# Decay-table products by quarters, key squares as tokens, values scaled on ScalarE

## What was changed

Key products are made in five pieces a head, laid out by 32-row quarters, so that `level` needs two products over all 128 partitions where it had eight over 32, beside the two for `Nc` and the one for `gbL`. The decay rows are loaded in five DMAs a tile where there were two, in the same order of columns. Squares of keys are taken on DVE from the staged key tokens and summed there, where ACT squared whole heads and TensorE summed them; the table rows come later in all programs. The multiplication of values with beta in the scan moves from DVE to ACT. Some steps change order.

```diff
+KK_PIECES = ((3, 0, 0, 4 * Q), (2, 0, 0, 2 * Q), (1, 2 * Q, 0, 2 * Q), (2, 3 * Q, 2 * Q, Q), (0, 3 * Q, 0, Q))
...
             def level_load(t):
...
-                for c in range(2):
-                    own = rows_of(c)
-                    sp.dma_start(gbA[t % 4][own], grow_d[t * 2 * H:(t + 1) * 2 * H, own].unsqueeze(0)
-                                 .broadcast_to([CH, 2 * H, CH])).then_inc(s[f"level_in{t % 4}"], 16)
+                rows = grow_d[t * 2 * H:(t + 1) * 2 * H, :]
+                for q, at, col, n in ((0, 0, 0, Q), (0, Q, 0, Q), (1, 0, 0, 2 * Q), (2, 0, Q, 2 * Q), (3, 0, 2 * Q, 2 * Q)):
+                    sp.dma_start(gbA[t % 4][Q * q:Q * q + Q, :, at:at + n], rows[:, col:col + n].unsqueeze(0)
+                                 .broadcast_to([Q, 2 * H, n])).then_inc(s[f"level_in{t % 4}"], 16)
...
             sp.wait_ge(s["grow_out"], 16)
+            sp.wait_ge(s["ssk_done"], TT_)
...
             def key_tokens(n):
...
                     act.wait_ge(s[f"tok_out{n % 2}"], 16 * (n // 2))
+                    act.wait_ge(s["ssk_done"], n - 1)
...
-            def key_squares(h):
...
-                A(sqK[h % 2][:], KV[:, H + h, :], ACT.Square).then_inc(s["keys_squared"], 1)
...
             def key_norms():
-                act.wait_ge(s["norm_sums"], H)
-                A(lnk[:].rearrange("p t h -> p h t"), norm_sums(), ACT.Ln, bias=biases[:, 0:1]).then_inc(s["g_act"], 1)
+                act.wait_ge(s["ssk_done"], TT_)
+                A(lnk[:], ssk[:], ACT.Ln, bias=biases[:, 0:1]).then_inc(s["g_act"], 1)
...
-            key_squares(0)
-            key_squares(1)
             centre(2)
...
             kv_tanh(3)
-            key_squares(2)
-            key_squares(3)
-            key_norms()
             key_tokens(0)
-            table_fields()
             key_tokens(1)
-            table_rows()
             centre(4)
...
             for n in range(4, TT_):
                 key_tokens(n)
+            key_norms()
+            table_fields()
+            table_rows()
             centre(5)
             high(unit_of(7))
             kv_tanh(5)
             level_exp(0)
             centre(6)
+            kv_tanh(6)
             level_exp(1)
-            kv_tanh(6)
             level_exp(2)
             centre(7)
...
+            def values(d, y):
+                b, t = dl[d], tile_of(d, y)
+                landed_at(act, "kv_in", d, y + 1)
+                seen(act, "y_val", d, y)
+                for h in range(H):
+                    last = A(b["vb"][:, h, :], b["kv"][:, H + h, :], ACT.Copy, scale=SC[:, t, d, BT + h:BT + h + 1])
+                done(last, "vb")
...
                     for d in range(2):
                         key_end(d, y)
+                        values(d, y)
...
+            def key_squares(n):
+                dve.wait_ge(s["tok_done"], n + 1)
+                V.tensor_tensor(sqst[n % 2][:], stage[n % 2][:], stage[n % 2][:], ALU.mult).then_inc(s["sq_tok"], 1)
+                dve.wait_ge(s["sq_tok"], n + 1)
+                V.tensor_reduce(ssk[:, n, :], sqst[n % 2][:], mybir.AxisListType.X, ALU.add).then_inc(s["ssk_done"], 1)
...
             def level(t):
...
-                for q in range(4):
+                decay = gbA[t % 4][:].rearrange("p (d h) n -> p d h n", d=2)
+                for d in range(2):
+                    V.tensor_tensor(AB[group_of(t, d)][:, :, lane_of(t, d)].rearrange("p n h -> p h n"),
+                                    heads(kk_bank(t))[:, :, 3 * Q:4 * Q], decay[:, d, :, Q:2 * Q], ALU.mult)
+                for q in (1, 3):
                     r = slice(Q * q, Q * q + Q)
-                    decay = lambda lo: gbA[t % 4][r, :, lo:lo + Q].rearrange("p (d h) n -> p d h n", d=2)
-                    for d in range(2):
-                        V.tensor_tensor(AB[group_of(t, d)][r, :, lane_of(t, d)].rearrange("p n h -> p h n"),
-                                        heads(kk_bank(t))[r, :, Q * q:Q * q + Q], decay(Q * (q % 2))[:, d], ALU.mult)
-                    if q % 2:
-                        lo = Q * (q - 1)
-                        V.tensor_tensor(Nc[r, t].rearrange("p (d h) n -> p d h n", d=2),
-                                        heads(kk_bank(t))[r, :, lo:lo + Q].unsqueeze(1).broadcast_to([Q, 2, H, Q]),
-                                        decay(0), ALU.mult)
+                    V.tensor_tensor(Nc[r, t].rearrange("p (d h) n -> p d h n", d=2),
+                                    heads(kk_bank(t))[r, :, 2 * Q:3 * Q].unsqueeze(1).broadcast_to([Q, 2, H, Q]),
+                                    decay[r, :, :, 0:Q], ALU.mult)
...
             low(unit_of(5))
             kv_silu(3)
+            key_squares(0)
+            key_squares(1)
+            kv_conv(4)
+            key_squares(2)
+            low(unit_of(6))
+            key_squares(3)
+            kv_silu(4)
+            for n in range(4, TT_):
+                key_squares(n)
             table_fields()
-            kv_conv(4)
-            low(unit_of(6))
-            kv_silu(4)
             kv_conv(5)
             low(unit_of(7))
             kv_silu(5)
             level(0)
             kv_conv(6)
+            kv_silu(6)
             level(1)
-            kv_silu(6)
+            level(2)
             kv_conv(7)
-            level(2)
             kv_silu(7)
...
             def pairs(t):
...
                 for h in range(H):
                     K = KV[:, H + h, t * P:t * P + P]
-                    last = M(ps[:, kk_bank(t), h * P:h * P + P], K, K, start=True, stop=True)
+                    for q, at, col, n in KK_PIECES:
+                        o = h * P + at
+                        last = M(ps[Q * q:Q * q + Q, kk_bank(t), o:o + n], K[:, Q * q:Q * q + Q], K[:, col:col + n],
+                                 start=True, stop=True)
...
-            beside = {(3, 0): table_turn, (3, 4): window_squares, (4, 4): table_sums, (5, 1): lambda: key_sums(0),
-                      (5, 2): lambda: key_sums(1), (5, 3): lambda: key_sums(2), (5, 4): lambda: key_sums(3), (6, 0): table_rows,
-                      (7, 2): lambda: pairs(0), (7, 5): lambda: pairs(1), (8, 2): lambda: pairs(2), (8, 6): lambda: pairs(3)}
+            beside = {(3, 0): table_turn, (3, 4): window_squares, (4, 4): table_sums, (7, 1): table_rows,
+                      (7, 4): lambda: pairs(0), (7, 6): lambda: pairs(1), (8, 2): lambda: pairs(2), (8, 6): lambda: pairs(3)}
```

More of the change, by code:

```diff
@@ L93, in constants @@
     m = {"ident": p == f, "ones": p >= 0, "UI": p <= f, "LI": p >= f, "US": p < f, "LS": p > f}
-    row, col = np.meshgrid(np.arange(P) % CH, np.arange(CH), indexing="ij")
-    below = np.where(row > col, 0.0, -BIG)
+    row, col = np.meshgrid(np.arange(P), np.arange(CH), indexing="ij")
+    below = np.where(np.where(col < Q, row // Q % 2 == 1, row % Q > col - Q), 0.0, -BIG)
     d32 = p // Q == f // Q
@@ L193, in build @@
     gwin = place("gwin", [TD, 2 * TQ])
+    ssk = place("ssk", [P, TT_, H])
     lnk = place("lnk", [P, TT_, H])
@@ L228, in build @@
     Nc = place("Nc", [P, TT_, 2 * H, Q], F32, NC_AT)
-    sqK = [place(f"sqK{k}", [P, T], F32, NC_AT + BLK * k) for k in range(2)]
     put = in_turn(NC_AT + 9216, blk(35))
-    put("abW_end", [P, H, 2 * P])
+    sqst = [put(f"sqst{k}", [P, H, P]) for k in range(2)]
     stage = [put(f"stage{k}", [P, H, P]) for k in range(2)]
@@ L303, in build @@
     low_d = nc.dram_tensor("low_d", (CH, TT_, 2 * H * CH), F32, kind="Internal").ap()
-    names = ("keys_squared norm_sums cst_in mat_in ones_in x_in0 x_in1 x_in2 x_in3 xw_in bias_set oz act_step sc_ready ada_used ada_second ada_third "
+    names = ("sq_tok ssk_done cst_in mat_in ones_in x_in0 x_in1 x_in2 x_in3 xw_in bias_set oz act_step sc_ready ada_used ada_second ada_third "
              "modrow_ready modps_ready mod_ready sq_ready sq_used sq_last st_done rstd_ready u_ready hH_ready hL_ready "
@@ L453, in tri_bank @@
         return bank_of(d)[1]
-    def norm_sums():
-        return ps[:, TAB_PS, 440:440 + H * TT_].rearrange("p (h t) -> p h t", h=H)
     def edge(k):
@@ L654, in level_sum @@
                 r = gbA[t % 4]
-                pool.wait_ge(s[f"level_in{t % 4}"], 32 * (t // 4 + 1))
+                pool.wait_ge(s[f"level_in{t % 4}"], 80 * (t // 4 + 1))
                 gp.tensor_tensor(r[:], r[:], per_head(cst[:, C_BELOW:C_BELOW + CH], 2 * H), ALU.add).then_inc(s["level_mask"], 1)
@@ L1463, in low_diagonal @@
                 last.then_inc(s["tx_diag"], 1)
[L1465 to L1469, removed]
             def window_weights():
@@ L1512, in _ @@
                     new_state(0, x)
-                if pre:
-                    for d in range(2):
-                        values(d, y)
                 if scan and x != LAST - 1:
```

## The computation

```python
def l2norm(x):
    return x * lax.rsqrt(jnp.sum(x * x, axis=-1, keepdims=True) + EPS)
...
kb = k * beta[..., None]
vb = v * beta[..., None]
a_mat = jnp.eye(CHUNK) + jnp.einsum('bhnid,bhnjd->bhnij', kb, k) * dec_strict
u_val = lax.linalg.triangular_solve(a_mat, vb, left_side=True, lower=True, unit_diagonal=True)
...
def step(s, inp):
    u_c, w_c, qk_c, qd_c, ke_c, dl_c = inp
    v_new = u_c - jnp.einsum('bhcd,bhde->bhce', w_c, s)
    o_c = jnp.einsum('bhcd,bhde->bhce', qd_c, s) + jnp.einsum('bhij,bhje->bhie', qk_c, v_new)
    s = s * dl_c + jnp.einsum('bhcd,bhce->bhde', ke_c, v_new)
    return s, o_c
```

## Baseline

| what | us |
|---|---|
| median of 3 runs | 614.19 |
| the profiled execution | 612.41 |
| its span | 610.6 |
| PE busy | 540.4 |
| DVE busy | 364.5 |
| ACT busy | 194.0 |
| POOL busy | 161.6 |

### Profiler output for the unedited kernel

The page is one execution under the profiler, slowest core; times in us unless marked ns, Lnnn a source line. Parts: engine busy times, 40 slices in busy tenths (PEclk is TensorE's granted clock), DMA queues, the critical chain, the costliest instruction groups (busy, mean ns, idle before and its releaser), DMA issues.

```text
span 610.6 us, 11411 instructions; the slowest of 8 cores (603.2 to 610.6 us)
## 1 busy us (share of the span) xinstructions
PE 540.4 (89%) x4558; PEld 494.4 (81%) x4558; DVE 364.5 (60%) x923; ACT 194.0 (32%) x407; POOL 161.6 (26%) x206
## 2 busy tenths in 40 slices
PE   0469999998996989799999998989869999999993
PEld 0248979998996979798788785759859999999993
DVE  2356752733376959943988876852357565665653
ACT  3554531735333332231344443342331000000003
POOL 0100002400362462698815989300000000000000
PEclk9979989998999899978999997876989999999998
DMA  8999120103633598763697786494435787877501
GB/s 238 322 297 298 54 69 1 34 35 88 193 77 104 144 274 303 213 211 102 165 271 230 214 253 196 138 305 160 145 131 177 254 253 234 257 247 262 180 1 39
DMA packets 55112, 109.44 MB, mean 179 GB/s; under 512 B 19340, under 2 KB 31188, under 8 KB 54548
## 3 DMA queue, kind: packets, MB, share of 16 engines
q1 hardware_dynamic: 52468, 104.00, 56.6%
q10 hardware_dynamic: 2592, 4.72, 2.0%
HBM read 101.65 MB, written 7.05 MB: 178 GB/s over the span
## 4 chain that ended last, share of the span: by engine, by line
PE 60%; DVE 16%; POOL 7%; DMA 5%; SPq 5%; ACT 4%; issue 3%; ACTq 0%; DVEq 0%
PE ps L2105 16%; PE ps L1705 9%; PE ps L2096 7%; PE ps L1707 5%; PE ps L1939 4%; POOL lanes_late L761 3%; POOL ptmp L758 3%; SPq L516 3%; PE ps L2036 3%; PE ps L1855 3%; DMA araw<-wts 2%; DVE ps L1388 2%; DVE acc L1255 2%; DVE ptmp L1385 2%; DVE XN L1322 1%
## 5 line engine op out<-in xcount | busy, mean ns | idle before, releaser
L1705 PE MATMUL ps<-hH,wH 128*128 128x384 f32 x192 | 69.2, 360 | 0.0
L1707 PE MATMUL ps<-hL,wH 128*128 128x384 f32 x192 | 66.5, 346 | 0.0
L1597 DVE SCALAR_TENSOR_TENSOR fa<-ps,cst,fa 128x120 f32<-128x120 f32 (+1 forms) x176 | 60.7, 345 | 6.2
L1255 DVE SCALAR_TENSOR_TENSOR acc<-ps,wqk,acc 128x378 f32<-128x378 f32 (+1 forms) x64 | 28.4, 506 | 33.8 <-ACT acc L874 33.5
L1139 ACT ACTIVATE fa<-fa 128x144 f32<-128x144 f32 x22 | 7.1, 323 | 126.3 <-DVE fa L1597 126.3
L1705 PE MATMUL ps<-hH,wL 128*128 128x384 f32 x192 | 44.7, 341 | 0.0
L758 POOL TENSOR_TENSOR ptmp<-XT,lanes_late 128x31 f32<-128x31 f32 (+15 forms) x62 | 36.8, 593 | 22.3 <-DVE lanes_late L1378 17.6
L1855 PE MATMUL ps<-uW,raw 128*128 128x212 f32 (+1 forms) x192 | 40.7, 374 | 0.0
L761 POOL TENSOR_TENSOR lanes_late<-lanes_late,ptmp 128x31 f32<-128x31 f32 (+15 forms) x62 | 39.3, 633 | 4.9
L1705 PEld LDWEIGHTS ps<-hH,wH 128*128 128x128 f32 x192 | 37.5, 196 | 1.7 <-issue 1.6
L1855 PEld LDWEIGHTS ps<-uW,raw 128*128 128x128 f32 x192 | 37.9, 222 | 0.4
(11 more groups left out here) (311 smaller groups left out, 1262.9 us busy)
## 6 DMA issues: line engine op xcount, KB each, us to landing
raw<-wts SPq DMA_DIRECT2D x61, 512.0 KB, 5.2
wF<-wts SPq DMA_DIRECT2D x50, 512.0 KB, 6.3
wX<-wts SPq DMA_DIRECT2D x24, 512.0 KB, 4.9
kv<-tok_d SPq DMA_DIRECT2D x18, 512.0 KB, 5.8
araw<-wts SPq DMA_DIRECT2D x15, 512.0 KB, 10.7
X<-xT SPq DMA_DIRECT2D x4, 1152.0 KB, 13.3
tok_d<-stage ACTq DMA_DIRECT2D x18, 256.0 KB, 5.3
gbA<-grow_d SPq DMA_DIRECT2D x18, 128.0 KB, 5.1
```

The source lines that it names most:

```text
L1255: last = V.scalar_tensor_tensor(out, z, w(tap), out, ALU.mult, ALU.add)
L1597: last = V.scalar_tensor_tensor(out, lat[:, dx:dx + COLS, rows_in], w(dy, dx), out, ALU.mult, ALU.add)
L1705: last = M(bank3(side, n), lhs, hH[k][:, c], start=(k == 0 and not lo), stop=bool(lo and k == KT - 1))
L1707: M(bank3(side, n), lhs, hL[k][:, c], start=False, stop=False)
```

## On the chip

Change in run time: -2.9%.

The changed kernel takes 595.97 us against 612.93 us before, medians of four runs each; the ratio is 0.971, with a 95% interval of 0.966 to 0.976. The change is faster by 17 us, where 4.7 us were forecast (614.19 to 609.5). The profiled execution took 595.26 us, its span 593.5 us.

A forecast was written before the change was run, and what follows sets the result against it. TensorE's unbroken key and value units, then a serial chain to the scan's start, were taken as the bound. Late tables cancelled 7.6 us; levels gave 4 to 6 us, values at most 1 us either way: 609.5 us, range 602 to 617.

The forecast's parts named there:

- the late tables eat the 7.6 us: Last key/value unit: levels 0 to 2 about 5 us late make TensorE wait, cancelling the 7.6 us gain.
- the norm sums: TensorE's key and value units: four groups on the chain at 1.90 us leave TensorE, 7.6 us.
- The store: Decay rows' store on SP's queue, issued at 149.49 us before, comes about 10 us later, needing all nine key tiles.
- The way from the store to the first decay load: SP's queue, after the decay rows' store: 5.3 us until the first decay load.
- The issues: Decay loads on SP's queue: 0.65 us or more an issue, 23 issues where 11 stood.
- The slack: DVE's levels 0 to 2 come out 5 us or so late, and TensorE waits for them in the last unit.
- Pieces of the key products: TensorE's split key products: five pieces a head instead of one, overlapping, 0.4 to 0.9 us more a tile.
- Levels on DVE: Before the first scan products: 1.8 us less a level, counted at levels 3, 7 and last; together 4 to 6 us.
- at most 1 us either way: Scan: beta products go from DVE to ACT, which waits there anyway; at most 1 us gain or loss.
- The other side: Late tables hold ACT in level_exp ahead of a centre copy; convolutions and TensorE slip 6 us more, time 620 us.

## Looking back

### Why the prediction was wrong

**Main cause of the result.** The key squares left TensorE. 36 float32 products of one column each, 1.90 us for each of four heads, stood in the row of TensorE's key and value units, where TensorE sets the pace. Putting the squares and sums back moved the first scan products from 247.4 to 259.1 us, all of what they had gained (258.6 us before); putting back 36 such products alone, read by nobody, moved them by 7.7 us. Another 2 to 3 us are TensorE's wait for the staged key tokens (median 3.3 us in the kernel before, 0.6 us in the changed one): ACT took the norms ahead of the first token, whose copy began at 137.39 us, and now begins that copy at 129.19 us. The second part of the result is the beta products on ACT, 4.8 us in the scan. The key products by quarters bring 1.5 to 4 us ahead of the first scan products.

**The step that failed: "the late tables eat the 7.6 us".** The forecast saw the norm sums, 7.6 us, with the right size, and then cancelled them. It had the store of the decay rows 10 us later, then 5.3 us to the first decay load, 0.65 us or more for each of 23 issues, so the first levels 5 us late, and TensorE waiting for them in its last key/value unit. Measured, TensorE hardly waited there, and where it did, for 0.3 us at most; the first figure is the length of the stretch, the second TensorE's busy time, in the changed kernel:

```profile
154.00:182.00 28.00, 28.00 (x293) 26.20 (x292) 18.63 (x36) 11.10 (x19) 15.85 (x14) 1.00 0.45 102
```

On the eight cores it was busy 27.5 to 28.0 of these 28 us. The step had four terms wrong.

- The store. ACT did have the rows ready 10 us later, at 154.0 us instead of 143.7 (medians of the cores), but the store only moved from 149.4 to 154.1 us. In the kernel before it stood 5.6 us on every core behind a weight load in SP's queue; in the changed kernel it was issued 0.03 us after the rows were ready. The rows on ACT and the weight load in the kernel before, and the rows in the changed one:

```profile
143.63 0.25 ACT L934 ACTIVATE grow<-ps 72x128 f32<-72x128 f32 x1
...
149.12 0.33 SPq L505 DMA_DIRECT2D raw<-wts  x1
```

```profile
153.78 0.25 ACT L925 ACTIVATE grow<-ps 72x128 f32<-72x128 f32 x1
```

- The way from the store to the first decay load took 1.7 us instead of 5.3. By the medians of the cores it is 1.7 us against 4.3. This goes with the moment: it was 4.2 us with the squares put back, and 1.6 us with the old key products and their two loads a tile. In the kernel before, a weight load and a key token store were still in flight when the store was issued, on every core; in the changed one nothing was.
- The issues. 23 issues took 12.8 us where 11 had taken 10.9 us: 0.56 us each against 0.99. Over the eight cores it is 0.58 against 0.92 us; with the squares put back (old moment, small pieces) 0.67 us, with the old key products (new moment, large pieces) 0.78 us. So both the smaller pieces and the new moment made an issue shorter. The last issue of the 23 in the changed kernel:

```profile
166.01 2.57 SPq L522 DMA_DIRECT2D gbA<-grow_d  x5
```

- The slack. In the kernel before, DVE's level 0 waited for no decay row on any core. Now it does wait, 4.6 to 6.5 us, and still it begins earlier, at 166.4 us instead of 170.3 (medians), and ends at 168.6 us instead of 173.9 on the slowest cores:

```profile
166.33 0.64 DVE L1322 TENSOR_TENSOR XN<-ps,gbA 128x128 f32<-128x128 f32 x2 [5.62 <-ACT gbL L931]
```

The mechanism of the forecast exists, and was missed by little. In the changed kernel the last key products of that unit began only 0.1 to 2.0 us after the level that they wait for. With the longer levels put back TensorE waited 2.2 to 2.7 us for it on every core. So the shorter levels, which the forecast counted only from level 3 on, are also what kept the late tables off TensorE.

**Pieces of the key products.** The forecast had 0.4 to 0.9 us more a tile, from no row. The four tiles beside the units take 0.99 us each against 0.89:

```profile
158.55 0.99 PE ps L1811 x26
```

The pieces overlap: a tile's 40 weight loads of 0.11 us each, 4.4 us in sum, lie within this 0.99 us. The Trainium skill, in "TensorEngine Tiling (Array Packing)", section "Key Properties", says that different tiles of the array work in parallel; by these durations the trace agrees.

**Levels on DVE.** The forecast had 1.8 us a level and 4 to 6 us together. The level read became 1.5 us shorter, but behind the last convolution levels stood behind loads: DVE's longest wait ahead of a level grew from 3.90 to 7.47 us. The size of the sum was off, and its place: 1.5 us are left at the last level, and 2.5 us stand ahead of the last centre copy, where the forecast had none of them. Together, from the 16th of ACT's 24 centre copies to the first scan products, they are worth 1.5 to 4 us: 95.1 us with the old products put back, against 91.1 to 93.6 us in the four profiles of kernels that have the changed program there. With the old products put back the outputs were turned within 1.1 us of the changed kernel, so the effect on the time is not resolved.

**Values on ACT, "at most 1 us either way".** The forecast gave no row for this bound, and it missed by 4 us. Put back on DVE, the products cost 4.9 us in the scan. Moved on DVE to the end of a scan step instead, they cost 6.8 us, so it is not their place alone. Two mechanisms are shown. One is on DVE's own chain between the end of the second elimination and the next state products; before (first fence) and after, DVE's timeline:

```profile
369.19 1.25 DVE L1392 STREAM_TRANSPOSE XN<-lanes_late 128x1024 f32<-128x1024 f32 x1 [3.00 <-POOL lanes_late L761]
370.45 1.12 DVE L1432 SCALAR_TENSOR_TENSOR S<-S,SC,ps 128x128 f32<-128x128 f32 x4
371.49 1.49 DVE L1469 TENSOR_TENSOR vb<-kv,SC 128x512 f32<-128x512 f32 x2
372.90 1.11 DVE L1432 SCALAR_TENSOR_TENSOR S<-S,SC,ps 128x128 f32<-128x128 f32 x4
```

```profile
358.38 1.25 DVE L1398 STREAM_TRANSPOSE XN<-lanes_late 128x1024 f32<-128x1024 f32 x1 [2.56 <-POOL lanes_late L760]
359.64 2.16 DVE L1438 SCALAR_TENSOR_TENSOR S<-S,SC,ps 128x128 f32<-128x128 f32 x8
```

Counted from the transpose, both state updates end 1.4 us earlier, at a moment when TensorE waits for them (1.3 us in the kernel before, 0.5 us in the changed one). The other is GpSimd: its second elimination, which sets the scan's pace for 45 us, takes 42.7 or 43.0 us in all five profiles with the products on ACT, and 44.6 to 45.3 us in all three with them on DVE. The Trainium skill, in "SBUF — State Buffer", section "Who interferes with whom", says that a DVE instruction with two SBUF inputs contends with a GpSimd instruction that reads SBUF. The beta products have two such inputs, and the trace agrees: 0.94 and 1.03 us against 0.61 and 0.69. The rest of the tail, some 1.7 of its 3.1 us, is not settled; the granted clock between 360 and 380 us was 0.76 to 0.85 on five cores of the kernel before and at least 0.98 on all of the changed one, but in the next 20 us it was 0.75 to 1.00 before and 0.59 to 0.86 after.

**The other side.** The way to 620 us was ACT held in the first exponent ahead of a centre copy. ACT did wait there, 5.65 us, but then copied at 166.27 us, and TensorE went on with its unit meanwhile: it lost nothing.

### What to carry to other kernels

Where one engine runs without a pause, a small side job on it costs its full length, even one that makes one column; price it, move it to an engine in slack, and do not cancel a gain that is sure against a wait that rests on queue lengths taken from another moment. Before moving a transfer by the time at which its data gets ready, look how long it stood in its queue with the data already there. Shortening a step that stands behind a load gives a longer wait for the load: look for what ended the idle time ahead of it, once per step. When work is moved off DVE beside a GpSimd chain on the critical path, count what GpSimd's own instructions gain, not only DVE's time.

### What the runs showed of the hardware

- A float32 product of one column costs TensorE as much as one of 128: 18 passes in 1.90 us (0.106 us each) for the norm sums, 8 passes in 0.89 us (0.111 us) for the whole key products. The weight load of a 128 by 128 block, 0.19 us each and overlapping, is alike in both, and fits as the reason; that was not tried.
- Elementwise products on DVE from PSUM and SBUF, 128 elements in each partition, came every 0.30 us over 32 partitions (1.20 us for four) and over 128 (0.61 us for two).
- An issue of a decay load on SP's queue took from 0.46 us (2.28 us for five) to 1.5 us (3.07 us for two in the kernel before). Smaller pieces made it shorter, 0.92 to 0.67 us in the old order of the program and 0.78 to 0.58 us in the new one, and so did the new order with pieces of one size, in which the token stores had landed before the first load.
